# Stick-breaking scores as three float32r passes, with the low parts made and copied apart from the high ones

**Profile.** The page is one execution under the profiler, slowest core; times in us unless marked ns, Lnnn a source line. Parts: engine busy times, 40 slices in busy tenths (PEclk is TensorE's granted clock), DMA queues, the critical chain, the costliest instruction groups (busy, mean ns, idle before and its releaser), DMA issues.

```text
span 1737.6 us, 34399 instructions
## 1 busy us (share of the span) xinstructions
PE 1725.2 (99%) x13556; PEld 1654.1 (95%) x13556; DVE 1183.3 (68%) x1713; ACT 751.4 (43%) x1044; POOL 7.6 (0%) x35
## 2 busy tenths in 40 slices
PE   9999999999999999999999999999999999999998
PEld 8999999999999999999999999999989999999887
DVE  7888767658457888874334777777876788888333
ACT  5455443234434232232223777777774423233222
POOL 0000000000000000000000000000000000000000
PEclk9999999999999999999999999999999999999999
DMA  4322332222232222223223222222222232323222
GB/s 163 123 85 87 98 104 79 76 73 73 61 98 85 92 89 87 94 94 101 84 86 104 70 74 79 77 77 81 76 63 91 90 93 88 97 86 109 100 85 80
DMA packets 43888, 154.22 MB, mean 89 GB/s; under 512 B 5136, under 2 KB 8208, under 8 KB 43168
## 3 DMA queue, kind: packets, MB, share of 16 engines
q1 hardware_dynamic: 42064, 146.10, 27.3%
q10 hardware_dynamic: 1744, 6.99, 1.1%
HBM read 146.62 MB, written 2.13 MB: 86 GB/s over the span
## 4 chain that ended last, share of the span: by engine, by line
PE 93%; DVE 4%; ACT 2%; issue 1%; DMA 0%; DVEq 0%; SPq 0%; ACTq 0%
PE gp L463 80%; PE small L680 1%; PE small L560 1%; PE small L731 1%; PE small L598 1%; PE small L508 1%; PE gp L839 1%; PE small L742 1%; DVE wlo L1367 1%; PE small L498 1%; PE small L702 1%; ACT whi L869 0%; PE small L491 0%; PE small L698 0%; DVE spb L1876 0%
## 5 line engine op out<-in xcount | busy, mean ns | idle before, releaser
L463 PE MATMUL gp<-hn_hi,whi 128*128 128x256 f32 (+2 forms) x3200 | 657.6, 287 | 1.0 <-DVE hn_lo L1752 0.6
L463 PE MATMUL gp<-hn_hi,wlo 128*128 128x256 f32 (+2 forms) x3200 | 647.2, 283 | 0.0
L463 PE MATMUL gp<-hn_lo,whi 128*128 128x256 f32 (+2 forms) x3200 | 645.7, 283 | 0.0
L869 ACT ACTIVATE whi<-raw 128x1024 fp32r<-128x1024 f32 (+1 forms) x248 | 273.1, 1101 | 678.3 <-PE gp L463 677.8
L1367 DVE TENSOR_TENSOR wlo<-raw,whi 128x1024 fp32r<-128x1024 f32 (+1 forms) x248 | 316.2, 1275 | 317.8 <-ACT whi L869 317.6
L463 PEld LDWEIGHTS gp<-hn_hi,whi 128*128 128x128 f32 x3200 | 500.5, 188 | 3.8 <-issue 1.3
L463 PEld LDWEIGHTS gp<-hn_lo,whi 128*128 128x128 f32 x3200 | 497.9, 188 | 0.0
L463 PEld LDWEIGHTS gp<-hn_hi,wlo 128*128 128x128 f32 x3200 | 497.1, 188 | 0.0
L463 PE MATMUL gp<-hid_hi,wlo 128*128 128x256 f32 (+1 forms) x506 | 132.3, 318 | 0.0
L463 PE MATMUL gp<-hid_hi,whi 128*128 128x256 f32 (+1 forms) x506 | 132.3, 318 | 0.0
L463 PE MATMUL gp<-hid_lo,whi 128*128 128x256 f32 (+1 forms) x506 | 131.9, 317 | 0.0
(11 more groups left out here) (277 smaller groups left out, 1841.6 us busy)
## 6 DMA issues: line engine op xcount, KB each, us to landing
raw<-in SPq DMA_DIRECT2D x217, 512.0 KB, 3.6
raw<-in SPq DMA_DIRECT2D x32, 704.0 KB, 4.1
cs_bc<-cs_scratch ACTq DMA_DIRECT2D x4, 1056.0 KB, 6.1
q_turned<-qs SPq DMA_DIRECT2D x16, 132.0 KB, 4.4
k_turned<-ks SPq DMA_DIRECT2D x16, 132.0 KB, 4.3
hT<-in SPq DMA_DIRECT2D x3, 528.0 KB, 6.8
out<-yT SPq DMA_DIRECT2D x6, 256.0 KB, 2.5
rdec<-in ACTq DMA_DIRECT2D x1, 1056.0 KB, 6.1
```

The source lines that it names most:

```text
L463: ins = pe.matmul(psum[:, h, c0:c0 + n_cols], wp[w.par][:, cols], rp[:, k0 + k, q0:q0 + n_cols], start=first and k == 0 and n == 0, stop=l ...
L869: act.activation(whi[w.par][:, 0:kt * P], raw[w.par][:, 0:kt * P], ACT.Copy).then_inc(hi_done, 1)
```

**Old kernel.**

- median of 3 runs: 1739.3 us (1739.27 to 1739.85)
- the profiled execution: its own time, its span: 1739.36 us, 1737.6 us
- busy: PE, DVE, ACT: 1725.2 us (99%), 1183.3 us (68%), 751.4 us (43%)
- chain that ended last, by engine: PE 93%, DVE 4%, ACT 2%, issue 1%
- TensorE clock granted: 0.999 of full speed

**Task.**

```python
def stick_breaking_attention(q, k, v):
    ...
    for s0, s1 in bounds:
        z = jnp.einsum('bqhd,bkhd->bhqk', q[:, s0:s1].astype(f32), k[:, :s1].astype(f32)) * scale
        strict = jnp.arange(s1)[None, :] < jnp.arange(s0, s1)[:, None]
        log_1m = jnp.where(strict, jax.nn.log_sigmoid(-z), 0.0)
        after = lax.cumsum(log_1m, axis=3, reverse=True) - log_1m
        w = jnp.where(strict, jnp.exp(jax.nn.log_sigmoid(z) + after), 0.0)
        outs.append(jnp.einsum('bhqk,bkhd->bqhd', w, v[:, :s1].astype(f32)))

def sb_lru_mixer(h, w_in, lru_conv_w, ...):
    u = h @ w_in
    q, k, v, gate, xr = split_cols(u, (SB_WIDTH, SB_WIDTH, SB_WIDTH, LRU_WIDTH, LRU_WIDTH))
    y_sb = stick_breaking_attention(...)
    xr = causal_dwconv(xr, lru_conv_w, lru_conv_b)
    y_lru = rg_lru(xr, ...) * jax.nn.gelu(gate.astype(jnp.float32))
    return jnp.concatenate([y_sb, y_lru], -1) @ w_out
```

**Patch.** The q and k of a pair go to one buffer each, in place of two in turn. ScalarE copies them to high parts (heads_hi), at the end of the block before, ahead of a split of weights; VectorE subtracts these to get low parts (heads_lo), behind the convolution. The swapped copies are made of the high parts and of the low parts apart, with three DMAs for each half in place of two. The scores become three float32r passes. The buffer lbuf goes, and its work is done in spb; ScalarE's weigh(n, 1) moves from the start of the next block to the end of its own, ahead of lru_root.

```diff
+            def turn_heads(n, k, q, kt, qt, split_done, landed):
+                sp.wait_ge(split_done, 2 * n + 2)
+                for e in range(2):
+                    to, own = slice(HEAD * (1 - e), HEAD * (2 - e)), slice(HEAD * e, HEAD * (e + 1))
+                    sp.dma_start(kt[to, :].bitcast(f32), k[own, :].bitcast(f32)).then_inc(landed, 16)
+                    sp.dma_start(qt[to, 0:N_META].bitcast(f32), q[own, 0:N_META].bitcast(f32)).then_inc(landed, 16)
+                    sp.dma_start(qt[to, N_META:].bitcast(f32), q[own, 256:T].bitcast(f32)).then_inc(landed, 16)
...
                         unit(At(10, i, W_L1 + 5 * b + c), w_l1[10 * i + 5 * b + c])
-                        if c == 1 and not (isinstance(i, int) and b == 0):
+                        if c == 2 and not (isinstance(i, int) and b == 0):
                             wait_count(sp, z_done, 4 * i + 2 * b - 2)
-                            turn_heads(i, b - 1)
+                            turn_hi(2 * i + b - 1)
+                        if c == 3 and not (isinstance(i, int) and b == 0):
+                            turn_lo(2 * i + b - 1)
...
             def scores(n, b, e, behind=None):
                 if e == 0:
-                    pe.wait_ge(turned_in, 64 * (n + 1))
-                for k0, q0, w, bk, c0 in SB_PIECES:
-                    if e == 1 and c0 == 0:
-                        pe.wait_ge(wb_done, 3 * n + SB_ORDER.index(bk) + 1)
-                    at = HEAD * (e if bk < 2 else 1 - e)
-                    kk, qq = (ks[b], qs[b]) if bk < 2 else (k_turned, q_turned)
-                    pe.matmul(sp_[:, bk, c0:c0 + w], kk[at:at + HEAD, k0:k0 + P],
-                              qq[at:at + HEAD, q0:q0 + w], start=c0 == 0, stop=True, skip_group_check=True)
+                    pe.wait_ge(hi_turned, 96 * (n + 1))
+                own, other = slice(HEAD * e, HEAD * (e + 1)), slice(HEAD * (1 - e), HEAD * (2 - e))
+                for p, (kk, qq, kt, qt) in enumerate(((k_hi, q_hi, kt_hi, qt_hi), (k_hi, q_lo, kt_hi, qt_lo),
+                                                      (k_lo, q_hi, kt_lo, qt_hi))):
+                    if e == 0 and p == 1:
+                        pe.wait_ge(lo_turned, 96 * (n + 1))
+                    for k0, q0, w, bk, c0 in SB_PIECES:
+                        first = p == 0 and c0 == 0
+                        if e == 1 and first:
+                            pe.wait_ge(wb_done, 3 * n + SB_ORDER.index(bk) + 1)
+                        if bk < 2:
+                            keys, queries = kk[own, k0:k0 + P], qq[own, q0:q0 + w]
+                        else:
+                            at = 0 if q0 == 0 else N_META + q0 - 256
+                            keys, queries = kt[other, k0:k0 + P], qt[other, at:at + w]
+                        pe.matmul(sp_[:, bk, c0:c0 + w], keys, queries, start=first, stop=p == 2,
+                                  skip_group_check=True)
...
+            def heads_hi(i, b):
+                for c, (dst, src) in enumerate(((q_hi, qs), (k_hi, ks))):
+                    t = At(10, i, T_L1 + 5 * b + c)
+                    act.wait_ge(pair_free[t.par], t.half + 1)
+                    act.activation(dst[:], src[:], ACT.Copy).then_inc(qkhi_done, 1)
...
-                if before:
-                    weigh(n - 1, 1)
-                else:
+                if not before:
                     split(1)
...
                 soft(n, 1, last)
+                if not out:
+                    heads_hi(i, b + 1)
                 split(following)
+                if not out:
+                    weigh(n, 1)
                 lru_root(n)
...
+            def heads_lo(n):
+                for c, (dst, src, hi) in enumerate(((q_lo, qs, q_hi), (k_lo, ks, k_hi))):
+                    ve.wait_ge(qkhi_done, 2 * n + c + 1)
+                    ve.tensor_tensor(dst[:], src[:], hi[:].bitcast(f32), ALU.subtract).then_inc(qklo_done, 1)
...
                 lru_in(i, b)
+                if before:
+                    heads_lo(n)
```

More of the change, by code:

```diff
@@ L195, in build @@
         ident_b = sb("ident_b", [P, P], mybir.dt.bfloat16)
-        never = sb("never", [P, P], mybir.dt.bfloat16)
         never2 = sb("never2", [P, 448], mybir.dt.bfloat16)
@@ L250, in build @@
             with scope() as s3:
-                qs = [sb(f"qs{s}", [P, T], f32, s3) for s in range(2)]
-                ks = [sb(f"ks{s}", [P, T], f32, s3) for s in range(2)]
-                q_turned, k_turned = (sb(n, [P, T], f32, s3) for n in ("q_turned", "k_turned"))
+                qs, ks = (sb(n, [P, T], f32, s3) for n in ("qs", "ks"))
+                q_hi, q_lo, k_hi, k_lo = (sb(n, [P, T], f32r, s3) for n in ("q_hi", "q_lo", "k_hi", "k_lo"))
+                kt_hi, kt_lo = (sb(n, [P, T], f32r, s3) for n in ("kt_hi", "kt_lo"))
+                qt_hi, qt_lo = (sb(n, [P, N_META + T - 256], f32r, s3) for n in ("qt_hi", "qt_lo"))
                 vs, gt, xc, tr = vr[:, 0, :], vr[:, 1, :], gr[:, 0, :], gr[:, 1, :]
@@ L257, in build @@
                 sv_tok = [sb(f"sv_tok{s}", [P, NT, P], f32, s3) for s in range(2)]
-                lbuf = sb("lbuf", [P, CAUSAL], f32, s3)
                 spb = sb("spb", [P, CAUSAL], f32, s3)
@@ L352, in build @@
             sem(n) for n in ("sum_done", "sphi_done", "later_done", "lathi_done", "latlo_done"))
-        turned_in = sem("turned_in")
+        qkhi_done, qklo_done, hi_turned, lo_turned = (sem(n) for n in ("qkhi_done", "qklo_done", "hi_turned", "lo_turned"))
         prep_done, spl_done, spl_ln, zero_done = sem("prep_done"), sem("spl_done"), sem("spl_ln"), sem("zero_done")
@@ L395, in _, with turn_hi, turn_lo @@
             stream(W_FO0, 16, w_fo0, KH)
[L397 to L407, removed]
+            def turn_heads(n, k, q, kt, qt, split_done, landed):
[5 more added lines that the diff above has]
+                    sp.dma_start(qt[to, N_META:].bitcast(f32), q[own, 256:T].bitcast(f32)).then_inc(landed, 16)
+            def turn_hi(n):
+                turn_heads(n, k_hi, q_hi, kt_hi, qt_hi, qkhi_done, hi_turned)
+            def turn_lo(n):
+                turn_heads(n, k_lo, q_lo, kt_lo, qt_lo, qklo_done, lo_turned)
             def l1_pair(i):
@@ L427, in _ @@
                 l1_pair(i)
-            for c in range(2):
+            for c in range(3):
                 unit(At(0, 0, W_OUT1 + c), w_out1[c])
             sp.wait_ge(z_done, 14)
-            turn_heads(3, 1)
-            for c in range(2, KD):
+            turn_hi(7)
+            unit(At(0, 0, W_OUT1 + 3), w_out1[3])
+            turn_lo(7)
+            for c in range(4, KD):
                 unit(At(0, 0, W_OUT1 + c), w_out1[c])
@@ L682, in scores @@
                 if behind is not None:
                     behind()
-                pe.matmul(sp_[:, 0, 0:P - N_META], ident_b[:], never[:, N_META:P], start=False, stop=True,
+                pe.matmul(sp_[:, 0, 0:P - N_META], ident_b[:], never2[:, N_META:P], start=False, stop=True,
                           skip_group_check=True)
-                pe.matmul(sp_[:, 1, 0:P], ident_b[:], never[:], start=False, stop=True, skip_group_check=True)
+                pe.matmul(sp_[:, 1, 0:P], ident_b[:], never2[:, 0:P], start=False, stop=True, skip_group_check=True)
@@ L1190, in soft @@
                 for b, w, at in reversed(SB_BANKS):
-                    ins = act.activation(lbuf[:, at:at + w], sp_[:, b, 0:w], ACT.Abs)
+                    ins = act.activation(spb[:, at:at + w], sp_[:, b, 0:w], ACT.Abs)
                 ch.link(ins)
-                ch.link(act.activation(lbuf[:], lbuf[:], ACT.Exp, scale=-1.0))
+                ch.link(act.activation(spb[:], spb[:], ACT.Exp, scale=-1.0))
                 between()
                 for b, w, at in reversed(SB_BANKS):
-                    act.activation(lbuf[:, at:at + w], lbuf[:, at:at + w], ACT.Ln, bias=1.0).then_inc(l_done, 1)
+                    act.activation(spb[:, at:at + w], spb[:, at:at + w], ACT.Ln, bias=1.0).then_inc(l_done, 1)
                 if behind is not None:
@@ L1267, in nsp_col @@
                 return nsp[:, bass.ds(n, 1)]
+            def heads_hi(i, b):
[3 more added lines that the diff above has]
+                    act.activation(dst[:], src[:], ACT.Copy).then_inc(qkhi_done, 1)
+            act.wait_ge(zero_done, 1)
             for c in range(1, 5):
                 split_hi(At(10, 0, W_L1 + c + 1))
+                if c == 3:
+                    heads_hi(0, 0)
             def lru_root(n):
@@ L1559, in later_constants @@
                 ve.tensor_copy(ident_b[:], ident)
-                ve.tensor_copy(never[:], cst[:, 4 * P:5 * P])
                 for at in (0, 272):
@@ L1875, in add @@
                     b, w, at = SB_BANKS[2 - k]
-                    ve.scalar_tensor_tensor(spb[:, at:at + w], sp_[:, b, 0:w], 0.0, lbuf[:, at:at + w], ALU.max,
+                    ve.scalar_tensor_tensor(spb[:, at:at + w], sp_[:, b, 0:w], 0.0, spb[:, at:at + w], ALU.max,
```

(14 more changed lines are left out.)

**Forecast.** The prediction took TensorE as the bound, with little slack on the other engines: 1739.3 - 6.5 (scores) + 8.5 (gates' delay) + 5 (low copies' stall) = 1746.3 us; it predicted 1746 us, range 1734 to 1757 us.

**Outcome.** The edit cost 0.92% of the run time.

The changed kernel took 1755.6 us (median of 4 runs, 1753.1 to 1757.6) where the kernel before took 1739.3 us in the same comparison: a ratio of 1.0092, 95% interval 1.0080 to 1.0103, or 16.3 us more. The profiled execution took 1753.1 us, with a span of 1751.4 us.

What follows compares the result with a forecast made beforehand.

Steps and rivals of the forecast that it cites:

- The scores gain 0.4 us a head, 6.5 us in all: Stick-breaking scores on TensorE: three float32r passes replace float32 matmuls, 1.72 to 1.3 us per head, saving 6.5 us over sixteen.
- Scaling by passes (three for four): Scores on TensorE: three float32r passes take about 3/4 of 1.72 us, if the two row halves go on overlapping.
- Two copies ahead of a split delay the gates 1.1 to 1.3 us, seven times, 8.5 us: ScalarE after the second head's softplus: two 128x528 copies, about 0.64 us each, delay convolution and gates, costing 8.5 us.
- The low copies cost 0.6 us of stall, eight times, 5 us: Before the scores: low copies start only after VectorE's subtractions behind the convolution, stalling 0.6 us eight times, 5 us.
- the 4.2 us that were left for the copies: Convolution's end to scores, 5.1 us, less 1.4 for subtractions, plus 0.45 for the first pass: some 4.2 for six copies.
- The way to the other side, hidden slack at the gates and copies within 4 us: 1733 us: Gates have hidden slack in most blocks, low copies land within 4 us, only the scores' gain remains: 1733 us; faster 0.18.
- the moved exponentials help little: Exponentials moved ahead of the square root help little, since TensorE hardly waited for them; no size given.

**Why the prediction was right in direction and too small.**

The main cause of the slowdown is the wait of the first head's second score pass for all six swapped low copies, three of which belong to the other head. With a semaphore for each head's copies, and nothing else changed, the kernel took 1742.2 us instead of 1755.6: 13.4 us less, where the whole slowdown was 16.3. Moving the two high copies behind the split, alone, took off 6.9 us (1748.7 us). In the profiled execution the wait is 7.3 us of stall over seven blocks, and in two of them TensorE's clock then fell to 0.50, so that the values' matmuls took 3.9 and 4.2 us instead of 2.5, which with the mask matmuls ahead of them is 3.2 us more in all. The median of the executions is another 2.5 us above the profiled one; no trace shows where.

The prediction gave 1746 us (1734 to 1757) and was over 9 us short: it had 7 us of loss, and 16.3 were measured. That the range held, by 1.4 us at its upper end, is in part luck: the gain was put 2.5 us too high and the delay of the gates some 3 us, which nearly cancels, and nothing in the sum stood for a falling clock. By its terms:

- *The scores gain 0.4 us a head, 6.5 us in all.* The mechanism holds, the size was too large. Unhindered scores went from 1.72 to 1.48 us: 0.25 us a head, 4.0 us. Scaling by passes (three for four) assumed that the two halves of TensorE's rows fill each other as well as before. In a pass of the changed kernel, the 400-column matmul starts 0.34 us after the 512-column one on the same half, together with the last of the four shorter matmuls of the other half that stand ahead of it in the program. A float32r pass over 1360 columns on all rows takes 0.61 us, and at that rate 512 columns would take 0.23 us. That the shorter matmuls hold the long one up is argued from these starts, and no run changed their order.
- *Two copies ahead of a split delay the gates 1.1 to 1.3 us, seven times, 8.5 us.* Right in mechanism, too large in size. The gates came 5.3 us later in all, by 0.95 to 1.07 us in four blocks and by 0.3 to 0.65 in three. The copies occupy 1.07 us, not 1.28, and some blocks had more slack than the one looked at. The kernel before with only these two copies put in took 1745.2 us, 5.7 more; with the copies moved behind the split, the changed kernel's gates came as early as before.
- *The low copies cost 0.6 us of stall, eight times, 5 us.* This is the term that was mis-sized: 13.4 us with the clock behind it, 7.3 of them stall seen in the profile. It set the 4.2 us that were left for the copies against one landing of 4.4 us, which gives 0.2 us; the rest of its 0.6 had no row behind it. But six copies are issued by one queue, 0.51 to 0.65 us apart. In the block with the longest stall the last was issued 3.1 us after the first and landed 6.3 us after the first issue, 2.1 us past those 4.2, and the stall there is 2.1 us. One landing was no measure either way: the 4.4 us came from copies issued 0.5 us behind a load of weights, and copies of the same size took 2.2 us in the changed kernel; that the load made the difference is argued. And the term had no price for the clock behind a stall.
- *The way to the other side, hidden slack at the gates and copies within 4 us: 1733 us.* It did not happen by itself. But with both waits taken away, and one load of weights put ahead of the last pair's copies, the kernel took 1736.1 us against 1739.5: the gain was there, and the placing of copies and waits hid it. With both waits taken away but that load behind the copies, it took 1741.4 us, since the load came late and TensorE waited 2.35 us for it at the last pair.

The measured parts nearly close the sum: 13.4 for the wait and 5.7 for the high copies, less 4.0 for the shorter scores, are 15.1 of the 16.3 us; what the rest is was not found. That the moved exponentials help little was right: in the changed stage TensorE waited 0.4 us in all for exponentials in the kernel before, and as much after.

**What to carry to other kernels.**

When work moves from the bounding engine to others, follow the order of each engine's program. Two copies of together 1.07 us cost up to that length in each block ahead of the step that another engine waited for, and nothing there when they stood behind it; but a copy that moves back pushes back what is queued behind it, here a load that then cost 2.35 us. Let a consumer wait only for the copies that it reads; several copies issued by one queue need a semaphore for each use, since the issues alone took 0.5 to 0.65 us each here. And price a stall of TensorE above its length: behind two of the seven stalls here the matmuls ran at half the clock.

**What the runs showed of the hardware.**

The clock does not follow a single stall by its length. In the kernel with the high copies moved behind the split, a stall of 0.93 us in the second block was followed by the lower clock, and a longer one of 1.91 us in the third was not. The second passes of the first head's scores in these two blocks:

```profile
998.54 0.50 PE L695 MATMUL small<-q_lo,k_hi 64*128 64x512 f32 x1 [0.93 <-DMA qt_lo<-q_lo]
...
1045.21 0.50 PE L695 MATMUL small<-q_lo,k_hi 64*128 64x512 f32 x1 [1.91 <-DMA qt_lo<-q_lo]
```

The stretches of the values' matmuls behind them (window, its length, busy time of each engine; granted clock third from the end):

```profile
1000.30:1002.00 1.70, 1.70 (x6) 0.46 (x7) 0.00 (x0) 1.63 (x4) 0.00 (x0) 0.50 0.55 222
1046.90:1049.30 2.40, 2.40 (x21) 1.27 (x20) 0.00 (x0) 2.30 (x4) 0.00 (x0) 1.00 0.29 116
```

A kernel with such stalls also varies more from one execution to the next: this one's runs lay between 1746.1 and 1753.6 us, at mean clocks from 0.998 down to 0.994, while those of the kernel without new stalls (a semaphore for each head, the high copies behind the split, the late load first) lay within 1.6 us. That the clock behind the stalls makes the spread is argued from the mean clocks; only one execution of each kernel was traced.

A copy inside the chip took a time that its size hardly moved, between 4 and 132 KB. In the changed kernel, between 1070 and 1095 us, by the DMA view (KB each, median us to landing):

```profile
kt_lo<-k_lo SPq DMA_DIRECT2D x2, 132.0 KB, 2.3
...
qt_lo<-q_lo SPq DMA_DIRECT2D x2, 4.0 KB, 2.2
```

4 KB took 2.2 us and 132 KB took 2.3; the low copies of 68 KB took 2.6 in the same view. The Trainium skill's page "DMA: Bandwidth & Descriptors", section "Anatomy of one DMA — SWDGE (gpsimd) path", gives about 2.0 us as the fixed part of a DMA issued from GpSimd. These were issued from SyncE, and in the trace their smallest copies took about as long, 2.2 us.
